# Cumulated decays by way of three bf16 parts and selector products, with the order of steps set anew

### What is the reference?

```python
dt = softplus(dt_raw + dt_bias)              # (B, L, 8 heads)
la = dt * A                                   # A = -exp(a_log)
cum = jnp.cumsum(la_chunk, axis=1)
decay  = exp(where(mask, cum[:, :, None] - cum[:, None, :], -inf))
scores = einsum('bihn,bjhn->bijh', C, B) * decay
y = einsum('bijh,bjhp->bihp', scores, x * dt) + einsum('bihn,bhpn->bihp', C * exp(cum), h)
h = exp(cum[-1]) * h + einsum('bjhp,bjhn->bhpn', x * dt * exp(cum[-1] - cum), B)
```

### What does the change do?

`la16` (DVE) lays the supertile's `la` out 16 times along the free axis. `cumT` (PE) multiplies that with the triangle in fp32, two products a supertile, so that the partitions 0 to 7, 64 to 71 and 96 to 103 hold the transposed cumulated sums of the 8 heads. `split` (DVE) rounds them to bf16 and puts the remainder, and the remainder of that, into the partition groups from 64 and from 96 on. `bcu` (PE) then multiplies in bf16 with a selector column that adds the three parts. The order of the steps is set anew in all slots; the diff shows the new steps and the part of the second slot and of the first in which they stand.

```diff
+            def cumT_step(s):
+                b = SHORT[("cumT", s)]
+                claim(b, ("csplit", 4 * s + 4))
+                q.wait_ge("la16_ok", s + 1)
+                for ci in range(2):
+                    ins = eng.matmul(bank[b][:, ci * 128:(ci + 1) * 128], lhsT=la16[:, ci, :],
+                                     rhs=tri_f[:, :], start=True, stop=True)
+                ins.then_inc(S["cumT_ps"], 1)
             def bcu_step(s, ci, g):
                 c = 2 * s + ci
                 claim(B_BCU[g], ("dec_ok", 2 * c + g + 1))
+                q.wait_ge("c_sel", 3)
+                q.wait_ge("csplit", 4 * s + 4)
                 for hh in range(4):
                     h = 4 * g + hh
-                    ins = eng.matmul(bank[B_BCU[g]][:, hh * 128:(hh + 1) * 128], lhsT=latok[s % 2][:, ci, h:h + 1].broadcast_to([128, 128]),
-                                     rhs=tri_f[:, :], start=True, stop=True)
+                    ins = eng.matmul(bank[B_BCU[g]][:, hh * 128:(hh + 1) * 128], lhsT=sel[:, h:h + 1].broadcast_to([128, 128]),
+                                     rhs=cum3[:, ci * 128:(ci + 1) * 128], start=True, stop=True)
                 ins.then_inc(S["bcu_ps"], 1)
...
+            def la16_step(s):
+                q.wait_ge("la_ok", s + 1)
+                q.wait_ge("cumT_ps", s)
+                eng.tensor_copy(out=la16[:, :, :].rearrange("p c (k h) -> p c k h", k=16), in_=latok[s % 2][:, :, :].unsqueeze(2).broadcast_to([128, 2, 16, 8])).then_inc(S["la16_ok"], 1)
+
+            def split(s):
+
+                r = bank[SHORT[("cumT", s)]][:, 0:SC]
+                q.wait_ge("cumT_ps", s + 1)
+                q.wait_ge("bcu_ps", 4 * s)
+                eng.tensor_copy(out=cum3[:, :], in_=r).then_inc(S["csplit"], 1)
+                q.wait_ge("csplit", 4 * s + 1)
+                tt(r[64:128, :], r[64:128, :], cum3[64:128, :], ALU.subtract, "csplit")
+                q.wait_ge("csplit", 4 * s + 2)
+                eng.tensor_copy(out=cum3[64:128, :], in_=r[64:128, :]).then_inc(S["csplit"], 1)
+                q.wait_ge("csplit", 4 * s + 3)
+                tt(cum3[96:128, :], r[96:128, :], cum3[96:128, :], ALU.subtract, "csplit")
...
     # first slot: the order of the next supertile's rates
-    out += nx(("softplus", n), ("dtexp", n), ("la", n), ("scan", n))
+    out += nx(("softplus", n), ("dtexp", n), ("scan", n))
+    out += nx(("la", n))
...
     # second slot, from the second output product to the gates
-    out += pv(("fsq", p, 0), ("wo", p, 1), ("res", p, 1))
-    out += norm_a[2:3]
-    out += [("at", *c), ("atm", *c)]
-    out += norm_a[3:]
-    out += norm_b[:2]
-    out += nx(("x", n, 4), ("xraw", n, 4), ("x", n, 5), ("xraw", n, 5))
-    out += [("mul", *c), ("o", *c), ("osq", *c), ("t1", *c)]
-    out += pv(("fin", p, 0), ("fsq", p, 1))
-    out += nx(("g", n, 0), ("gsil", n, 0), ("g", n, 1), ("gsil", n, 1))
-    out += [("kv", *c), ("S", *c)]
+    out += pv(("fsq", p, 0), ("wo", p, 1))
+    out += [("at", s, 1)]
+    out += nx(("x", n, 4))
+    out += pv(("res", p, 1))
+    out += n2(("xnT", t, 0))
+    out += [("mul", s, 1), ("atm", s, 1)]
+    out += n2(("xnTg", t, 0), ("xsq", t, 1), ("xn", t, 1))
+    out += pv(("fin", p, 0), ("fsq", p, 1))
+    out += nx(("xraw", n, 4))
+    out += [("osq", s, 1), ("t1", s, 1)]
+    out += nx(("x", n, 5), ("xraw", n, 5))
+    out += [("o", s, 1)]
+    out += nx(("la16", n), ("cumT", n), ("split", n), ("g", n, 0), ("gsil", n, 0), ("gsil", n, 1))
+    out += [("kv", s, 1), ("S", s, 1)]
+    out += nx(("g", n, 1))
+    out += [("y", s, 1)]
+    out += [("y1", s, 1)]
...
     # second slot, the end: alr, wa and dt are n2 steps, of the supertile after the next
-    out += norm_b[4:6]
-    out += nx(("z", n, 2), ("zsil", n, 2), ("conv", n, 5), ("xsil", n, 5), ("halo", n))
-    out += [("ysum", *c)]
-    out += nx(("z", n, 3), ("zsil", n, 3))
-    out += norm_b[6:]
+    out += n2(("alr", t))
+    out += [("hbf", s, 1)]
+    out += nx(("z", n, 2), ("zsil", n, 2), ("zsil", n, 3))
+    out += nx(("z", n, 3))
+    out += nx(("halo", n), ("xsil", n, 5))
+    out += [("ysum", s, 1)]
+    out += n2(("wa", t))
+    out += n2(("dt", t))
```

More of the change, by code:

```diff
@@ L37 @@
     + ["xt0", "xt1", "xr0", "xr1", "yst0", "yst1", "par", "par_fng", "out_state", "out_conv"]
-    + ["c_pool", "c_dve", "c_nba", "c_A", "c_Aexp", "c_fold"]
+    + ["c_pool", "c_dve", "c_nba", "c_A", "c_Aexp", "c_fold", "c_sel"]
     + ["xn_sq", "xn_rs", "xn_ok", "xnT_ps", "xnT_ok", "alr_ps", "alr_ok", "wa_ps", "sp_ok", "dt_ps", "dt_add", "dt_ok", "la_ok",
-       "scan_ok", "ebf_ok", "enb_ok", "ebl_ok", "k_ps", "k_ok", "q_ps", "q_ok",
+       "la16_ok", "cumT_ps", "csplit", "scan_ok", "ebf_ok", "enb_ok", "ebl_ok", "k_ps", "k_ok", "q_ps", "q_ok",
        "x_ps", "xraw_ok", "xtap_ok", "conv_ok", "xsil_ok", "halo_ok", "g_ps", "g_ok", "z_ps", "z_ok"]
@@ L103, in v4 @@
     return ap.rearrange("p (h i) -> p h i", h=h)
[L106 to L112, removed]
-def prologue():
[L116 to L131, removed]
@@ L134, in last_norm @@
[L134 to L145, removed]
+def prologue():
+    return [("xsq", 0, 0), ("xn", 0, 0), ("xsq", 0, 1), ("xn", 0, 1), ("zsq",), ("xnT", 0, 0), ("xnTg", 0, 0), ("xnT", 0, 1), ("xnTg", 0, 1), ("wcast", 0),
+            ("wcast", 2), ("zxn",), ("alr", 0), ("dt", 0), ("wa", 0), ("softplus", 0), ("dtexp", 0), ("rates", 0), ("la", 0), ("scan", 0), ("la16", 0),
+            ("cumT", 0), ("split", 0), ("wcast", 1), ("x", 0, 0), ("xraw", 0, 0), ("xraw", 0, 1), ("eb", 0), ("ebl", 0), ("zxnT",), ("zxnTs",), ("k", 0, 0),
+            ("ktT", 0, 0), ("x", 0, 1), ("ktT", 0, 1), ("k", 0, 1), ("q", 0, 0), ("wcast", 3), ("wcast", 4), ("xsq", 1, 0), ("xn", 1, 0), ("xsq", 1, 1),
+            ("xn", 1, 1), ("qtT", 0, 0), ("q", 0, 1), ("qtT", 0, 1), ("xnT", 1, 0), ("xnTg", 1, 0), ("x", 0, 2), ("xraw", 0, 2), ("conv", 0, 0), ("x", 0, 3),
+            ("xraw", 0, 3), ("conv", 0, 1), ("x", 0, 4), ("xraw", 0, 4), ("conv", 0, 2), ("x", 0, 5), ("xraw", 0, 5), ("conv", 0, 3), ("xnT", 1, 1),
+            ("xnTg", 1, 1), ("conv", 0, 4), ("conv", 0, 5), ("wcast", 5), ("wcast", 6), ("gates",), ("zp", "a"), ("zp", "dt"), ("zdta",), ("zp", "qk"),
+            ("ze", "qk"), ("wcast", 7), ("wcast", 8), ("xsil", 0, 0), ("xsil", 0, 1), ("xsil", 0, 2), ("xsil", 0, 3), ("xsil", 0, 4), ("xsil", 0, 5),
+            ("halo", 0), ("alr", 1), ("dt", 1), ("wa", 1)]
@@ L148, in first_slot @@
 def first_slot(s):
-    c, n, p = (s, 0), s + 1, s - 1
-    more = n < NSC
+    p, n, t = s - 1, s + 1, s + 2
     def nx(*steps):
[L154 to L166, removed]
@@ L167, in first_slot @@
-    out += [("ccol", *c)]
-    out += nx(("softplus", n), ("dtexp", n), ("la", n), ("scan", n))
[L169 to L176, removed]
@@ L177, in first_slot @@
-    out += [("dec", *c, 0), ("dec", *c, 1), ("sc", *c), ("xtok", *c), ("scm", *c), ("xdt", *c)]
-    out += nx(("k", n, 0), ("k", n, 1), ("ktT", n, 0), ("ktT", n, 1))
-    out += [("at", *c), ("atm", *c)]
[L180 to L210, removed]
@@ L211, in first_slot @@
-    out += nx(("xsil", n, 1), ("conv", n, 2))
-    out += [("ysum", *c)]
[L213 to L229, removed]
+        return list(steps) if n < NSC else []
@@ L238, in at7 @@
         return list(steps) if s == NSC - 1 else []
[L240 to L245, removed]
+    out = [("ccol", s, 0), ("cum", s, 0), ("bcu", s, 0, 0), ("bcu", s, 0, 1)]
@@ new lines, in first_slot @@
+    out += pv(("xres", p))
+    out += at7(("zld",), ("zldS", 2), ("zc",), ("zQ", 0), ("zQ", 1))
+    out += nx(("softplus", n), ("dtexp", n), ("scan", n))
+    out += at0(("zdt",), ("zdA",), ("zalrT",))
+    out += nx(("la", n))
+    out += at0(("zalr",), ("zwa",), ("zaadd",), ("za",))
+    out += pv(("og", p, 1), ("yg", p, 1))
+    out += at0(("zdAe",))
+    out += pv(("orms", p, 1), ("yrms", p, 1))
+    out += [("v", s, 0), ("ecum", s, 0, 0), ("vtok", s, 0), ("diff", s, 0, 0), ("ecum", s, 0, 1), ("diff", s, 0, 1)]
@@ new lines, in first_slot @@
+    out += at0(("wcast", 9), ("wcast", 10), ("late",))
+    out += nx(("x", n, 0), ("x", n, 1), ("xraw", n, 0))
+    out += [("kt", s, 0), ("ktok", s, 0)]
+    out += nx(("xraw", n, 1), ("eb", n), ("ebl", n))
+    out += [("dec", s, 0, 0), ("dec", s, 0, 1), ("sc", s, 0), ("xtok", s, 0), ("scm", s, 0), ("xdt", s, 0)]
+    out += nx(("k", n, 0), ("k", n, 1), ("ktT", n, 0), ("ktT", n, 1))
+    out += [("at", s, 0), ("atm", s, 0)]
+    out += nx(("x", n, 2), ("xraw", n, 2), ("q", n, 0), ("q", n, 1), ("qtT", n, 0), ("qtT", n, 1))
@@ new lines, in first_slot @@
+    out += at0(("zp", "x0"), ("ze", "x0"), ("zp", "x1"), ("ze", "x1"))
+    out += [("mul", s, 0)]
+    out += at0(("g", s, 0), ("gsil", s, 0), ("g", s, 1), ("gsil", s, 1))
+    out += pv(("gt", p, 0))
+    out += [("o", s, 0)]
+    out += at0(("g", s, 2), ("gsil", s, 2), ("g", s, 3), ("gsil", s, 3))
+    out += [("osq", s, 0), ("t1", s, 0)]
+    out += at0(("zbuf",), ("zbufT",), ("zu",))
```

(162 more changed lines are left out.)

2 lines of the change are left out of this document (1 added, 1 removed).

### What does the profiler show before the change?

How to read it: one execution, slowest core, us unless ns; L and a number is a source line. 1 busy time by engine, 2 the same in 40 slices (tenths; PEclk the granted TensorE clock), 3 DMA queues, 4 the chain that set the end, 5 groups by cost and what they waited for, 6 DMA issues and landing times.

```text
span 684.9 us, 14794 instructions; the slowest of 8 cores (681.8 to 684.9 us)
## 1 busy us (share of the span) xinstructions
PE 572.7 (84%) x4764; PEld 420.1 (61%) x4764; DVE 434.6 (63%) x913; ACT 360.2 (53%) x731; POOL 146.1 (21%) x229
## 2 busy tenths in 40 slices
...
GB/s 235 338 268 199 163 170 81 100 1 2 62 124 1 2 62 124 3 1 63 124 2 1 92 95 2 1 33 155 1 32 61 112 32 74 147 133 106 17 32 42
DMA packets 16327, 56.39 MB, mean 82 GB/s; under 512 B 4566, under 2 KB 5369, under 8 KB 13820
## 3 DMA queue, kind: packets, MB, share of 16 engines
...
...
## 4 chain that ended last, share of the span: by engine, by line
PE 57%; DVE 17%; issue 12%; ACT 8%; DMA 2%; POOL 2%; DVEq 1%; SPq 1%; ACTq 0%; POOLq 0%
PE pb L776 15%; PE pb L563 11%; PE pb L799 8%; PE pb L788 8%; PE pb L664 3%; PE pb L640 3%; DVE xsT L1282 2%; DMA wbrg<-w_units 2%; DVE xnT L1279 2%; ACT L992 2%; DVE cacc L1282 2%; PE pb L826 2%; PE pb L922 1%; DVE xr L1282 1%; DVE y L1282 1%
## 5 line engine op out<-in xcount | busy, mean ns | idle before, releaser
L563 PE MATMUL pb<-xnT,w_in_bf 128*128 128x256 bf16 (+1 forms) x1216 | 165.2, 290 | 27.1 <-DVE xnT L1279 11.9
L563 PEld LDWEIGHTS pb<-xnT,w_in_bf 128*128 128x128 bf16 (+1 forms) x1216 | 119.5, 103 | 60.1 <-issue 34.8
L776 PE MATMUL pb<-xnT,w_in_bf 128*128 128x256 bf16 x1024 | 126.1, 278 | 2.2 <-DVE tmp L1517 2.1
L776 PEld LDWEIGHTS pb<-xnT,w_in_bf 128*128 128x128 bf16 x1024 | 100.7, 100 | 18.4 <-issue 4.0
L1694 POOL TENSOR_TENSOR mrgT<-tg 128x256 bf16<-128x256 f32 x64 | 51.1, 798 | 187.4 <-DVE tg L1282 185.3
L992 ACT ACTIVATE th<-pb 128x512 f32<-128x512 f32 x64 | 38.0, 594 | 88.7 <-PE pb L776 88.6
L1282 DVE SCALAR_TENSOR_TENSOR tg<-th,pb 128x512 f32<-128x512 f32 x64 | 43.8, 685 | 55.0 <-PE pb L788 43.1
L799 PE MATMUL pb<-wout,mrgT 128*128 128x512 bf16 x256 | 59.6, 387 | 0.5 <-POOL mrgT L1694 0.5
L1282 DVE SCALAR_TENSOR_TENSOR xsT<-xbc_raw,par,xsT 128x256 f32<-128x256 f32 x96 | 52.4, 545 | 7.6 <-ACT xsT L992 0.5
L992 ACT ACT_TABLE_LOAD x35 | 44.9, 1283 | 10.6 <-DMA xt<-xp 6.6
L1288 DVE TENSOR_SCALAR pb<-pb,ccol 128x128 f32<-128x128 f32 x128 | 34.7, 352 | 14.7 <-ACT rs L992 14.5
...
## 6 DMA issues: line engine op xcount, KB each, us to landing
...
```

The lines of the kernel that those rows point to most:

```text
L563: ins = eng.matmul(bank[b][0:m, 0:SC], lhsT=w_cols(name, kc, c0, m), rhs=xnT[s % 3][:, kc, :], start=kc == 0, stop=kc == 7)
L776: ins = eng.matmul(bv[:, j, :], lhsT=w_cols(gate, kc, (m % 4) * 128, 128), rhs=xnT[s % 3][:, kc, :], start=kc == 0, stop=kc == 7)
```

### How fast was the old version?

| what | value |
|---|---|
| median of 3 runs | 687.07 us |
| the profiled execution | 686.46 us, span of its slowest core 684.9 us |
| TensorE (PE) busy | 572.7 us, 84% of the span |
| VectorE (DVE) busy | 434.6 us, 63% |
| ScalarE (ACT) busy | 360.2 us, 53% |
| chain that ended last | PE 57%, DVE 17%, issue 12%, ACT 8% |
| `bcu` products (L664) | 256 records, each logical product as two |

### What did the forecast say?

TensorE was taken to bound most of a supertile, VectorE the second slot's stretch. Terms -1.4 - 1.9 + 2.75 gave about -0.6 us a supertile, 4 us over seven, plus 3 us last supertile and 1 us tail: 679 us, range 664 to 692.

### Did it help?

Change in run time: +0.83%.

The change makes the kernel slower: 693.25 us (median of 4, 692.02 to 693.57) against 687.32 us for the kernel before beside it, a ratio of 1.0083, 95% interval 1.0064 to 1.0102. In some executions the cores of one die had a lower granted clock and took longer; such executions are left out throughout, which leaves two of the kernel with the bf16 products alone (670.06 and 669.68 us, of which the mean is used) and three of the change with its new steps early (676.01 to 676.68 us).

A forecast was written before the change was run, and what follows sets the result against it.

The forecast's parts named there:

- TensorE's work: Whole kernel: bf16 broadcast products save 1.4 us a chunk, 22 us in all; cumT returns 4, about 18 us net.
- The stretch from `bcu` of chunk 1 to the last residual: Before the second slot's VectorE stretch: shorter bcu lets that stretch begin 1.4 us earlier a supertile.
- The stretch between the last residual and the rank projection: Second slot, VectorE the limit: la16, a PE round trip and four split operations add 2.5 to 3 us a supertile.
- The stretch from the rank projection to the next score product: dt behind wa starts softplus sooner; second bcu's 1.4 us and part of its wait gained: 1.9 us.
- The whole and the ends: About 0.6 us gained a supertile, 4 us over seven; last supertile, without split, some 3 us, tail 1 us.
- The strongest way to the other side: PE waits at cumT behind VectorE's mul, final scaling and t1, 4 us a supertile; later waits unshrunk; 692 us.
- The chance of 0.22 for a slower kernel: Whole kernel: chance 0.22 of slower, beside 0.66 faster and 0.12 within 0.3%.

### Why was the prediction wrong?

The prediction gave 679 us, 0.66 for faster, in a range up to 692 us; the change takes 693.25 us, 0.8% slower. The main cause is the place of three small steps that make the input of the shorter products: la16 (VectorE lays the rates out), cumT (TensorE transposes and sums them) and split (VectorE parts the sums in three). They stand in the stretch of the second slot in which VectorE is the limit, with TensorE's cumT between two steps of VectorE. With them left out for all supertiles but the first, the changed kernel took 669.9 us, so they cost 23.4 us, while shorter products earn 6.6 us and the order of steps, set anew along with them, 10.7 us. (687.2 - 10.7 - 6.6 + 23.4 = 693.3 us; the terms are differences of neighbouring kernels, so the sum closes by itself.) Moving the three steps into the first slot, where VectorE has room, took the changed kernel from 693.3 to 676.2 us.

Step by step, in one supertile:

- **TensorE's work.** The prediction took 1.4 us a chunk for the bf16 products `bcu` and about 18 us net for the kernel. TensorE's busy time did fall, by 15.7 us. This was right, and says little of the span.
- **The stretch from `bcu` of chunk 1 to the last residual: -1.4 us forecast, -1.42 measured** (13.39 to 11.97 us). Here TensorE is busy all but 0.1 us, and its work counts in full.
- **The stretch between the last residual and the rank projection, where VectorE is busy 95% of the time: +2.75 us forecast, +6.37 measured** (11.94 to 18.31 us). This is the step that failed, a term of the sum with less than half its size. The forecast counted la16, a trip to TensorE and four dependent operations at 2.5 to 3 us. These took 3.93 us: 0.28 for la16, 1.51 that VectorE waits for cumT, 2.14 for the split. With the three steps left out the stretch is 14.40 us, 3.91 less. The other 2.46 us the forecast put at nothing; they come with the order set anew and the shorter products. The two bf16 products of `mul` take 1.59 us in place of 0.76, and VectorE waits for `y`, the products of the SSD output, 0.96 us in place of 0.17 even without the three steps. With fp32 products in the new order the stretch is 13.59 us, so 1.65 us of it is the order's.
- **The stretch from the rank projection to the next score product: -1.9 us forecast, -1.87 measured** (12.04 to 10.17 us). The size is right by luck. The 1.4 us of the shorter `bcu` aren't gained here: from the start of `bcu` to that of `v`, the projection of the values, it takes 2.21 us in place of 1.86, since `v` waits 1.61 us for the softplus, whose PSUM bank it takes over. What was gained is 1.45 us from the rank projection to `bcu`, the same products at a higher granted clock, and 0.77 us behind `v`, of which 0.56 are a shorter wait for the normalised output. The clock of the first 3.69 us of the kernel before and the first 4.00 of the kernel after (length, PE busy, granted clock, DMA share, GB/s):

```profile
330.42:334.11 3.69, 3.69 (x32) 0.54 0.03 8
```

```profile
338.44:342.44 4.00, 4.00 (x49) 1.00 0.02 4
```

- **The whole and the ends.** By the forecast a supertile was to gain 0.6 us; over five of them it loses 2.45 us each. The end was to give 4 us and gives 6.1.
- **The strongest way to the other side** was told as 692 us, by TensorE waiting 4 us a supertile at cumT behind `mul`, the final scaling and `t1`, without the later waits shrinking. The place was right and the time near, but the wait is 2.4 us, the later waits did shrink (13.4 to 5.7 us in four supertiles), and new ones came, so that its 692 us against 693 is partly luck. The chance of 0.22 for a slower kernel was too low: in the diff la16 stands behind five VectorE steps from the last residual on, eight operations.
- **The start.** The prediction left out the prologue. Against the same order with fp32 products the changed kernel is 2.4 us late at the first `cum` (55.2 against 52.8 us) and 4.4 us at supertile 1 (132.3 against 127.9); the first cumT waits 4.4 us for la16.

What the clock has to do with it: TensorE waits 1.84 us for the masked scores, after which the clock is still 1.00, and 2.42 us for la16, and from there on runs 6.26 us at a granted clock of 0.51. cumT, whose four records take a mean of 275 ns when the steps stand early, takes 443 ns. The Trainium skill, "TensorE: Matmul & The Clock Gate", section "HAM oscillation — how this bites in real kernels", describes a case of this for waits on DMA: the next group of products starts at the lower clock. This trace agrees for a wait on VectorE, with 0.51 behind the two waits and 1.00 in the 11.97 us stretch without them. Not every pair of waits does it: with fp32 products in the same order, 1.48 and 1.23 us of waiting in this stretch leave the clock at 1.00.

VectorE's wait for `y` doesn't come back from cumT. In four supertiles it is 0.7 us in the kernel before, 5.7 in the change, but 5.2 with the three steps left out, 5.2 with them early, and 4.9 with fp32 products: it belongs to the new order.

The clock alone isn't the cause, and TensorE's wait at cumT isn't either. With cumT moved behind two gate projections TensorE no longer waits for la16, and the kernel takes 685.6 us, 7.7 us less than the change; the rest stays: in its trace VectorE still waits 1.52 us for cumT, and `h`, the product of the SSD state, then waits 1.92 us for a state update that stands behind the split. The granted clock over the stretch hardly differs (0.79, in the change 0.81), so it isn't seen to earn the 7.7 us; its share wasn't isolated.

Where the shorter products' gain went: with nothing to be made they earn 6.6 us of the 19 us or so that they take from TensorE. Against the same order with fp32 products the kernel loses 3.0 us up to supertile 1, and from there on gains 8.7 us, 1.2 us a supertile, which is close to one chunk's 1.4. In place of the other chunk's share the trace shows the wait of `v` for the softplus, 1.6 us a supertile and absent with fp32 products. With their input made in the first slot nothing of that gain is left: 676.2 against 676.5 us with fp32 products in the same order, 4.0 us lost up to supertile 1 and 3.6 us won behind it.

The new order's own 10.7 us lie at the ends. From supertile 2 to supertile 6 it takes 269.3 us against 269.2 before; it is 2.3 us ahead at the start of supertile 2, and gains 8.5 us from supertile 6 on, where the sample tokens are worked in. No experiment tells which of its moves does that. Nor is it settled why the parts cost 5 us in the old order when they stand early, and nothing in the new one: in the old order 4.6 us of that are there before supertile 1 begins, and from there on the shorter products win nothing back.
